# The order of a hybrid decoder layer, planned with a charge for each change of TensorE's array tiling

**Trace summary.** The page is one execution under the profiler, slowest core; times in us unless marked ns, Lnnn a source line. Parts: engine busy times, 40 slices in busy tenths (PEclk is TensorE's granted clock), DMA queues, the critical chain, the costliest instruction groups (busy, mean ns, idle before and its releaser), DMA issues.

```text
span 1768.7 us, 60653 instructions; the slowest of 8 cores (1760.3 to 1768.7 us)
## 1 busy us (share of the span) xinstructions
PE 1660.0 (94%) x23125; PEld 954.9 (54%) x23125; DVE 1142.4 (65%) x2364; ACT 1030.5 (58%) x1887; POOL 168.1 (10%) x213
## 2 busy tenths in 40 slices
PE   7898999899989999999999999999899999999998
PEld 3544555455555555555555555545456666666443
DVE  4665886677765888888989797988843222222443
ACT  4679888888876766767676766767531111111222
POOL 2000000000000001111111111110311111100000
PEclk9899999899999999999999999999999999999999
DMA  9732223022202021404040404040356565543442
GB/s 244 104 62 74 39 39 85 30 39 39 37 16 50 15 50 26 74 15 85 13 87 3 86 15 85 15 85 15 62 96 109 102 98 99 102 78 62 150 154 111
DMA packets 65857, 121.48 MB, mean 69 GB/s; under 512 B 39973, under 2 KB 40206, under 8 KB 62302
## 3 DMA queue, kind: packets, MB, share of 16 engines
q0 software_dynamic: 24512, 72.91, 25.0%
q1 hardware_dynamic: 41070, 44.70, 8.4%
HBM read 177.10 MB, written 13.47 MB: 108 GB/s over the span
## 4 chain that ended last, share of the span: by engine, by line
PE 74%; DVE 11%; issue 8%; ACT 5%; DMA 1%; DVEq 0%; ACTq 0%; SPq 0%
PE pb L1020 23%; PE pb L1236 12%; PE pb L1246 6%; PE pb L1277 6%; PE pb L949 4%; PE pb L1104 3%; PE pb L1123 3%; PE pb L1084 2%; PE pb L1110 1%; DVE s_ARENA L1802 1%; PE pb L1064 1%; PE pb L983 1%; PE pb L969 1%; PE pb L1172 1%; PE pb L1105 1%
## 5 line engine op out<-in xcount | busy, mean ns | idle before, releaser
L1020 PE MATMUL pb<-s_hTB,s_WB 128*128 128x512 bf16 x1536 | 394.8, 386 | 0.1
L1236 PE MATMUL pb<-s_hTB,s_WB 128*128 128x347 bf16 (+1 forms) x1440 | 214.8, 311 | 1.0 <-ACTq L1295 1.0
L1942 DVE TENSOR_TENSOR s_ARENA<-pb,s_ARENA 128x347 f32<-128x347 f32 (+1 forms) x96 | 49.8, 519 | 246.4 <-PE pb L1246 245.0
L1541 ACT ACTIVATE s_ARENA<-pb 128x347 f32<-128x347 f32 (+1 forms) x90 | 41.4, 461 | 283.8 <-PE pb L1236 283.8
L1020 PE MATMUL pb<-s_HA,s_WB 128*128 128x512 bf16 x768 | 197.8, 386 | 0.2 <-DVE s_shc L1676 0.2
L1020 PEld LDWEIGHTS pb<-s_hTB,s_WB 128*128 128x128 bf16 x1536 | 126.2, 99 | 126.2 <-issue 7.3
L1236 PEld LDWEIGHTS pb<-s_hTB,s_WB 128*128 128x128 bf16 x1440 | 140.7, 98 | 71.9 <-issue 1.4
L1415 ACT CAST s_ARENA<-pb 128x512 bf16<-128x512 f32 x192 | 109.9, 584 | 94.6 <-PE pb L1105 94.3
L747 POOL DMA_DIRECT2D s_WB<-w_in x106 | 57.1, 539 | 1028.9 <-PE pb L1020 424.9
L1246 PE MATMUL pb<-s_HA,s_ARENA 128*128 128x347 bf16 (+1 forms) x768 | 115.7, 311 | 0.0
L1422 ACT CAST s_ARENA<-pb 128x512 bf16<-128x512 f32 x160 | 93.7, 586 | 34.7 <-PE pb L1123 34.3
(11 more groups left out here) (268 smaller groups left out, 3388.5 us busy)
## 6 DMA issues: line engine op xcount, KB each, us to landing
s_WB<-w_in POOLq DMA_DIRECT2D x106, 512.0 KB, 6.0
s_hTB<-xprev SPq DMA_DIRECT2D x8, 1024.0 KB, 13.1
s_ARENA<-xown SPq DMA_DIRECT2D x8, 1024.0 KB, 5.2
s_hTB<-xown SPq DMA_DIRECT2D x8, 1024.0 KB, 5.3
yp<-s_hTB SPq DMA_DIRECT2D x16, 512.0 KB, 2.7
s_ARENA<-wout POOLq DMA_DIRECT2D x11, 512.0 KB, 7.3
s_ARENA<-swkv SPq DMA_DIRECT2D x8, 512.0 KB, 4.9
o_wkvs<-s_ARENA SPq DMA_DIRECT2D x8, 512.0 KB, 4.0
```

Of the source, the lines that this page charges most:

```text
L1020: i = pe.matmul(ps(key)[:, 0:PT], lhsT=wt[:, kc, :], rhs=HT[p // 2][:, kc, cols(p)], start=(kc == 0), stop=(kc == 15))
L1236: i = pe.matmul(ps(st, h)[:, 0:c.stop - c.start], lhsT=wt[:, kc, :], rhs=hTB[:, kc, c], start=(kc == 0), stop=(kc == 15))
```

**Old kernel.**

| | us |
|---|---|
| median of three runs | 1771.46 (1768.93 to 1822.88) |
| the profiled execution's own time | 1769.79 |
| its span, slowest core | 1768.7 |
| TensorE (PE) busy | 1660.0 (94%) |
| VectorE (DVE) busy | 1142.4 (65%) |
| ScalarE (ACT) busy | 1030.5 (58%) |
| GpSimd (POOL) busy | 168.1 (10%) |

**Reference program.**

```python
h = rmsnorm(x, norm_g)
z = h @ w_in
...
zs = z_sh + rwkv_mu * (z_prev - z_sh)
...
w = -jax.nn.softplus(-(w_decay0 + jnp.tanh(zw) @ w_decay_up).astype(jnp.float32)) - 0.5
decay = jnp.exp(-jnp.exp(w))
a = jax.nn.sigmoid((w_iclr0 + za @ w_iclr_up).astype(jnp.float32))
...
# wkv7_scan: per token
sa = jnp.einsum('bhvk,bhk->bhv', S, a_t)
S = S * d_t[:, :, None, :] + sa[..., None] * b_t[:, :, None, :] + v_t[..., None] * k_t[:, :, None, :]
y = jnp.einsum('bhvk,bhk->bhv', S, r_t)
...
# rg_lru: h_t = a_t h_(t-1) + sqrt(1-a_t^2) (i_t x_t)
...
merged = jax.nn.sigmoid(m_r) * y_r + jax.nn.sigmoid(m_g) * y_g
out = x + merged @ w_out
```

**Modification.** The play-through now keeps the tiling ("w" whole array, "l" for the lora step, "q" quarter tiles) that TensorE's last step had, and adds TURN, 0.11 us, to a step of another one. The durations of TensorE's steps are lowered to those between like steps. A term STAY in the rank of a step of another tiling is there, with the value 0.0. Two VectorE durations (`qa`, `po`), SWITCH (the rank's penalty for a table load on ScalarE) and AHEAD (how far a step may run ahead of the hindmost) are changed too, and every value of `LANES`. `warm` steps leave the kept tiling alone. The lines that emit instructions are the same.

```diff
 LANES = {
-    "xs": (0.764, 12.262), "z0": (-2.781, -1.592), "lora0": (-0.999, -1.67), "kk0": (-2.208, -0.713), "cl0":
-    (-1.109, -1.898), "kkr0": (-1.474, -2.38), "av0": (-2.198, -1.332), "ex0": (-1.563, -2.073), "a0": (-1.339,
...
+    "xs": (0.771, 12.396), "z0": (-2.74, -1.358), "lora0": (-1.382, -1.695), "kk0": (-1.843, -1.212), "cl0":
+    (-0.668, -2.029), "kkr0": (-1.4, -2.313), "av0": (-2.38, -1.276), "ex0": (-1.015, -1.781), "a0": (-1.166,
...
-LOAD, SWITCH = 1.29, 0.84
+LOAD, SWITCH = 1.29, 1.227
...
-            op(st, "P", 0.33, (("x", p, k // 4 if p == 0 else 3), "AD"[p < 2]), banks=[("p", 1, 1, [(st, "D")])])
+            op(st, "P", 0.225, (("x", p, k // 4 if p == 0 else 3), "AD"[p < 2]), banks=[("p", 1, 1, [(st, "D")])])
...
-                op(st, "P", 0.9 + 0.6 * len(banks) * (q == 3), (of(k, *g, q - 1), "P"), (("z24", p), "P"), banks=banks)
+                op(st, "P", 0.865 + (0.4 if samp else 0.25) * len(banks) * (q == 3), (of(k, *g, q - 1), "P"), (("z24", p), "P"), banks=banks)
...
-        op(st, "P", 0.45 if samp else 0.33, (("zl", p), "A"), banks=[("m", 2, 1, [(st, "A")])] + (
+        op(st, "P", 0.3 if samp else 0.21, (("zl", p), "A"), banks=[("m", 2, 1, [(st, "A")])] + (
...
-        pe(of("kks"), 1.16 if samp else 1.04, "D", 0.68 if samp else 0.61, (of("kk"), "A"), ring="m", n=1 + samp)
+        pe(of("kks"), 1.07 if samp else 0.94, "D", 0.68 if samp else 0.61, (of("kk"), "A"), ring="m", n=1 + samp)
...
-                pe(of("am", x, g), 0.34, "D", 0.6, (of("b2"), "D"), chain_done)
+                pe(of("am", x, g), 0.24, "D", 0.6, (of("b2"), "D"), chain_done)
...
-        pe(of("y1"), 0.36, "D", 0.6, (of("b2"), "D"), free)
-        op(of("qa"), "D", 0.34, *am1, free)
-        pe(of("lx", 0, 0), 0.36, "A", 0.48, (of("y1"), "D"), *am1)
-        pe(of("ly", 0), 0.36, "A", 0.48, (of("lx", 0, 0), "P"))
-        pe(of("tk", 0), 0.62, "A", 0.91, (of("b2"), "D"), chain_done)
-        pe(of("tk", 1), 0.62, "D", 0.67, (of("b2"), "D"), (of("sh", 2), "D"), chain_done, free)
+        pe(of("y1"), 0.26, "D", 0.6, (of("b2"), "D"), free)
+        op(of("qa"), "D", 0.5, *am1, free)
+        pe(of("lx", 0, 0), 0.26, "A", 0.48, (of("y1"), "D"), *am1)
+        pe(of("ly", 0), 0.26, "A", 0.48, (of("lx", 0, 0), "P"))
+        pe(of("tk", 0), 0.53, "A", 0.91, (of("b2"), "D"), chain_done)
+        pe(of("tk", 1), 0.53, "D", 0.67, (of("b2"), "D"), (of("sh", 2), "D"), chain_done, free)
...
-                pe(of("lx", lev, g), 0.45 if lev < 4 else 0.63, "A", 0.48, (of("ly", lev - 1), "A"), (of("lx", lev - 1, g if 2 <= lev <= 4 else 0), "A"),
+                pe(of("lx", lev, g), 0.35 if lev < 4 else 0.51, "A", 0.48, (of("ly", lev - 1), "A"), (of("lx", lev - 1, g if 2 <= lev <= 4 else 0), "A"),
...
-            op(of("h", ch), "P", 0.2, *([(of("h0"), "A"), (of("pp"), "D")] + ta if ch == 0 else [(of("h", ch - 1), "D")]),
+            op(of("h", ch), "P", 0.11, *([(of("h0"), "A"), (of("pp"), "D")] + ta if ch == 0 else [(of("h", ch - 1), "D")]),
...
-            pe(of("y"), 0.9, "A", 0, (of("h", 6), "D"), (of("rt"), "D"))
+            pe(of("y"), 0.78, "A", 0, (of("h", 6), "D"), (of("rt"), "D"))
...
-            op(of("po"), "D", 1.48, (of("pn"), "D"), (of("rs"), "D"), (of("bos"), "D"))
+            op(of("po"), "D", 1.9, (of("pn"), "D"), (of("rs"), "D"), (of("bos"), "D"))
...
-AHEAD = 1.04
+AHEAD = 1.008
 WARM = 0.5
+STAY, TURN = 0.0, 0.11
+WHOLE = {"x", "xt", "xts", "st", "z24", "z", "lz", "rg", "lg", "me", "kks", "bos", "pm", "pv", "sb", "sr"}
+
+
+def tiling(st):
+
+    return "w" if st[0] in WHOLE else "l" if st[0] == "lora" else "q"
...
     loaded = None
+    shape = None
...
                 rank = x.place + SWITCH * (x.table is not None and x.table != loaded)
+                if e == "P":
+                    rank += STAY * (tiling(x.step) != shape)
...
             if best.table is not None and best.table != loaded:
                 us, loaded = us + LOAD, best.table
+            if e == "P" and tiling(st) != shape:
+                us, shape = us + TURN, tiling(st)
```

More of the change, by code:

```diff
@@ L226, in worklist @@
             st = ("xt", p, k)
-            op(st, "P", 0.33, (("x", p, k // 4 if p == 0 else 3), "AD"[p < 2]), banks=[("p", 1, 1, [(st, "D")])])
+            op(st, "P", 0.225, (("x", p, k // 4 if p == 0 else 3), "AD"[p < 2]), banks=[("p", 1, 1, [(st, "D")])])
             op(st, "D", 0.4 + 0.2 * (p == 0), (st, "P"))
         if p == 3:
-            op(("xts", 3), "P", 0.53, (("x", 3, 4), "A"), banks=[("p", 1, 1, [(("xts", 3), "D")])])
+            op(("xts", 3), "P", 0.4, (("x", 3, 4), "A"), banks=[("p", 1, 1, [(("xts", 3), "D")])])
             op(("xts", 3), "D", 0.32, (("xts", 3), "P"))
@@ L239, in worklist @@
     for i in range(5):
-        op(("st", i), "P", 0.9, (("z24", 1), "P"), banks=[("p", 1, 1, [(("st", i), "D")])])
+        op(("st", i), "P", 0.57, (("z24", 1), "P"), banks=[("p", 1, 1, [(("st", i), "D")])])
         op(("st", i), "D", 0.3, (("st", i), "P"))
@@ L288, in worklist @@
                (("xts", 3), "D"))
-            pe(of("bos"), 1.16 if samp else 1.04, "D", 0.68 if samp else 0.61, (of("bo"), "D"), ring="m", n=1 + samp, more=[(of("sh", 2), "D"), (of("po", back=4), "D")])
+            pe(of("bos"), 1.07 if samp else 0.94, "D", 0.68 if samp else 0.61, (of("bo"), "D"), ring="m", n=1 + samp, more=[(of("sh", 2), "D"), (of("po", back=4), "D")])
         op(of("ex"), "A", 1.26, (of("cl"), "D"), done, table="E")
@@ L311, in worklist @@
             if lev < 5:
-                pe(of("ly", lev), 0.36, "A", 0.48, (of("ly", lev - 1), "A"), (of("lx", lev - 1, 0), "A"), (of("lx", lev - 1, 1), "A"),
+                pe(of("ly", lev), 0.26, "A", 0.48, (of("ly", lev - 1), "A"), (of("lx", lev - 1, 0), "A"), (of("lx", lev - 1, 1), "A"),
                    (of("lx", lev, 0), "P"), (of("lx", lev, 1), "P"))
-        pe(of("wv"), 0.36, "A", 0.48, (of("tk", 1), "D"), *[(of("am", 0, g), "D") for g in gs])
+        pe(of("wv"), 0.26, "A", 0.48, (of("tk", 1), "D"), *[(of("am", 0, g), "D") for g in gs])
         for g in range(2):
-            pe(of("ta", g), 0.34, "DA"[g == 0], (0.48, 0.6)[g], (of("lx", 5, 0), "A"), (of("wv"), "A"), chain_done, (of("ta", g - 1), "P"))
+            pe(of("ta", g), 0.24, "DA"[g == 0], (0.48, 0.6)[g], (of("lx", 5, 0), "A"), (of("wv"), "A"), chain_done, (of("ta", g - 1), "P"))
         ta = [(of("ta", 0), "A"), (of("ta", 1), "D")]
-        pe(of("pp"), 0.36, "D", 0.6, *ta, (of("tk", 0), "A"))
+        pe(of("pp"), 0.26, "D", 0.6, *ta, (of("tk", 0), "A"))
         if full:
-            pe(of("rt"), 0.36, "D", 0.6, *ta)
+            pe(of("rt"), 0.26, "D", 0.6, *ta)
         if p == 2:
@@ L334, in worklist @@
         done = [(of("lgate"), "A")]
-        op(of("lgate"), "P", 0.55 if samp else 0.46, (of("lb"), "A"), banks=[("p", 2, 1, done)] + ([("m", 2, 1, done)] if samp else []))
+        op(of("lgate"), "P", 0.55 if samp else 0.44, (of("lb"), "A"), banks=[("p", 2, 1, done)] + ([("m", 2, 1, done)] if samp else []))
         op(of("lgate"), "A", 1.48 if samp else 1.16, (of("lgate"), "P"), (of("lh", back=1), "D"), table="S")
@@ L341, in worklist @@
         if full:
-            pe(of("y"), 0.9, "A", 0, (of("h", 6), "D"), (of("rt"), "D"))
+            pe(of("y"), 0.78, "A", 0, (of("h", 6), "D"), (of("rt"), "D"))
             w[of("y"), "P"].banks = [("p", 1, 1, [(of("ye"), "A")])]
             op(of("ye"), "A", 0.48, (of("y"), "P"), (of("po", back=1), "D"))
-            pe(of("pm"), 1.16 if samp else 1.04, "D", 0.68 if samp else 0.61, (of("ye"), "A"), (of("sb", 4), "D"), ring="m", n=1 + samp)
+            pe(of("pm"), 1.07 if samp else 0.94, "D", 0.68 if samp else 0.61, (of("ye"), "A"), (of("sb", 4), "D"), ring="m", n=1 + samp)
             op(of("pm"), "A", 0.54, (of("pm"), "D"))
@@ L350, in worklist @@
             op(of("rs"), "D", 0.68 if samp else 0.6, (of("rs"), "A"))
-            pe(of("pv"), 1.16 if samp else 1.04, "A", 1.5 if samp else 1.3, (of("pm"), "A"), ring="m", n=1 + samp, table="E")
+            pe(of("pv"), 1.07 if samp else 0.94, "A", 1.5 if samp else 1.3, (of("pm"), "A"), ring="m", n=1 + samp, table="E")
             op(of("pn"), "D", 0.68, (of("pv"), "A"))
-            op(of("po"), "D", 1.48, (of("pn"), "D"), (of("rs"), "D"), (of("bos"), "D"))
+            op(of("po"), "D", 1.9, (of("pn"), "D"), (of("rs"), "D"), (of("bos"), "D"))
             done = [(of("lo"), "D")]
@@ L366, in worklist @@
                 op(st, "G", 2, (of("b2"), "A") if i == 0 else (of("sb", i - 1), "P"), (("sb", 3, hp - 1, 4), "P"), (("xts", 3), "D"))
-                op(st, "P", 0.53, (st, "G"), banks=[("p", 2, 1, [(st, "D")])])
+                op(st, "P", 0.44, (st, "G"), banks=[("p", 2, 1, [(st, "D")])])
                 op(st, "D", (2.59, 1.36, 2.8, 3.0, 2.6)[i], (st, "P"), (of("sb", i - 1), "D"), (("sy", 3, hp - 1), "S"))
```

**After the run.** Change in run time: -1.5%.

The changed kernel takes 1744.83 us (median of four runs, 1743.73 to 1916.14), against 1770.32 us of the kernel before run beside it (1768.93 to 1822.88). The ratio is 0.9853, with a 95% interval of 0.9834 to 0.9872: 25.5 us or 1.5% faster. Here and in the experiments, the long runs at the upper ends of the ranges had a lower granted clock on one die and are left out of the comparison.

A forecast was written before the change was run, and what follows sets the result against it. The prediction took the kernel to be bound by TensorE. Its terms, 6 for tiling changes + 5 for idle time + 1 for table loads - 2 for averaged durations, gave 10 us: 1761 us, range 1742 to 1777 us.

The forecast's parts named there:

- the 2% that was held likeliest: Whole kernel: time within 2% of before, chance 0.88; faster by over 2% had 0.09, slower by over 2% 0.03.
- the merge did not move: From 1330 us the order is fixed by other code, so at most the first three quarters of the span can move.
- 5 us net were allowed for TensorE's idle time: Ordered part, 200 to 1330 us: of 68.3 us idle on TensorE, a better order may win 5 us net of new waits.
- one in sixteen of 940: Ordered part: of about 940 changes of tiling, some 94 us, a better order drops one in sixteen, 6 us.
- the charge alone as moving the simulated time: Play-through: only the charge for a change of tiling moves the modelled clock, and the lanes were fitted anew to it.
- 1 us was allowed for fewer of them: ScalarE: higher SWITCH may save a few table loads of 1.28 us, counting only where ScalarE is busier; 1 us.
- the strongest way to a slower kernel: Chain steps nearer their evictions, ScalarE's x stage twice more ahead: two 4.3 us waits, as much in small ones; 1788 us.
- The forecast's last term: Ordered part: 2 us lost because the plan's durations remain averages.

**Why the prediction was wrong.**

**The direction was right, the size was not.** A gain of about 10 us was forecast (1761 us), and 25.5 us were measured (1770.32 to 1744.83 us, ratio 0.9853, 0.9834 to 0.9872). The time lies near the fast end of the forecast range of 1742 to 1777 us, and within the 2% that was held likeliest; that it still fell inside was luck, as no term of the forecast stood for what saved the most. As forecast, the merge did not move (456.3 and 456.6 us), and the whole gain lies in the part that the play-through (the simulation on the host that fixes the order) arranges.

**The step that failed: 5 us net were allowed for TensorE's idle time.** The forecast took the idle time for waits behind ScalarE that a new order lengthens as often as it shortens, and did not ask which instruction ended each wait. It fell by 23.5 us in the ordered part (98.4 to 74.9 us of idle before the merge), while busy time there fell by 2.7 us (1214.0 to 1211.3 us).

**The main cause.** The new order freed TensorE from waits for VectorE steps that are held behind a GpSimd product of 1.9 us (it spreads values of the sampled tokens for TensorE, five times per head pair). That is shown for about half of the gain. The second half of the ordered part repeats one pattern for each head pair, here called a period; five periods are alike in either order. In each of these the old order put four VectorE instructions against that product. Three of them took 2.2, 1.7 and 2.3 us in place of 0.77, 0.42 and 0.25, and TensorE waited for what followed. The new order still has three instructions held in a period, for 3.3 us in all against 5.5 us before, but TensorE waits for none of them for more than 0.5 us.

The like periods of 92.4 us became 87.7 us; over five of them 24.5 us were saved. With the product shortened to 0.29 us and the old order untouched, the kernel fell from 1771.01 to 1737.69 us and its period from 92.4 to 87.0 us; the new order with the same edit gained only 20.3 us, and its period fell from 87.7 to 85.7 us. The play-through, which knows of no holds, gives these periods 87.6 and 85.1 us, close to what the chip takes without the long product. So 3.4 of the 4.7 us per period are these collisions.

Over the whole kernel, about half of the gain goes with these collisions: the difference between the orders falls from 25.5 to 13.2 us. The other half was not isolated by a run, and its cause stays open. The traces show 7.5 us less idle in the first half, where the product doesn't run, and 1.3 us per period in the second half that stay without it, against 4.7 us more idle in the last stretch before the merge.

**Why VectorE is held.** The Trainium skill, SBUF — State Buffer, section Who interferes with whom, says that a VectorE instruction with two SBUF inputs contends with a GpSimd instruction that reads SBUF, that one in a 2-port mode (`tensor_scalar` can be one) contends with GpSimd, and that whichever issues first has the shared ports for its whole instruction. The traces fit this: of the VectorE instructions that began while the product ran, none that read PSUM was lengthened (36 before and 60 after). Of those that read only SBUF, 23 of 33 were before and 27 of 38 after, by 0.08 us or more; of those that were not, eight before and six after are `TENSOR_REDUCE`, which was never lengthened.

**The changes of tiling were mis-sized too.** It was forecast that one in sixteen of 940 would go, for 6 us. The played-through order held 1124 before and holds 1095 after, 29 fewer; at the 0.1 us of the timeline that is 3 us. In a like period they went from 88 to 86. The forecast spoke of the charge alone as moving the simulated time; the lowered durations of TensorE's steps and the two changed VectorE durations move it as well. The term STAY, which would hold back a step of another tiling, is 0.0. With the charge for a change of tiling and the lowered TensorE durations alone, the kernel took 1772.54 us in its profiled execution, and its shortest was 1768.24 us: no gain.

**What stays open.** The change also raised the list's durations for two VectorE steps (`qa` 0.34 to 0.5 us, `po` 1.48 to 1.9 us), which lie between their free time and their held time (`po` took 1.5 us from step to step when free, 2.9 us when held before and 3.3 us after). Whether this steered the fitted places to where a hold costs TensorE nothing, or the fit found them by chance, was not tried; nor were the two other settings, how far a step may run ahead and the penalty for a table load.

**Table loads gave nothing.** 1 us was allowed for fewer of them; both traces have 104, at 1283 ns. Of the strongest way to a slower kernel, longer waits behind ScalarE, the opposite came: the 4.26 us wait near 314 us vanished.

**The clock had a part, but a higher clock alone gained nothing.** It rose from 0.982 on the slowest core to 0.988, and in the like periods from 0.98 to 1.00. In each like period of the old order TensorE ran one stretch of 3.4 us at half clock (1.2 GHz, as from 968.2 to 971.6 us), 0.3 to 1.0 us after the end of a wait of 1.9 to 2.0 us behind a held VectorE step. Those stretches are part of the 8.2 us of busy time that the five periods lost. The old order without the long product has 1.00 there too, so in that order the lower clock went with the holds. The kernel with the charge alone had 0.987 to 0.993, and on its slowest core 1.00 in the like periods, where the longest wait was 1.4 us; it was no faster.

**What could have been read beforehand.** The chain of waits before showed one `TENSOR_SCALAR` of 128x64 at 2.0 to 2.4 us, once in each period of 92 us, though its shortest time is 0.25 us. The forecast's last term, 2 us lost because the list's durations remain averages, had the right suspicion and no instruction to it.

**What to carry to other kernels.**

Where an order is computed from a list of durations, compare each instruction's shortest and longest time in the trace first: one that takes 0.25 us and at times 2.3 us depends on something that the list doesn't hold. Look at what GpSimd did at that moment. And durations and the places fitted to them should be measured together, as a part alone can give nothing or a loss. Here TensorE's durations with the charge took 1772.5 us and the places 1797.1 us, against 1771.0 us before and 1744.8 us with the whole change.

**What the runs showed of the hardware.**

- Shortening a GpSimd instruction that ran for 1.9 us, 40 times in the kernel and 77.7 us in all, saved 33 us of the kernel's time though GpSimd was busy for 10% of the span. In the new order, where TensorE waits less for what is held, it saved 20 us.
- A held VectorE instruction ended by its own usual length less 0.1 to 0.2 us after GpSimd's: 0.05 to 0.06 us after it for one of 0.25 us, 0.28 for one of 0.42, 0.55 for one of 0.77, and 1.08 for one of 1.23. That fits an instruction that does its work after the product, and not one that merely runs slower beside it.
- GpSimd's issue of a DMA can hold one too. A `TENSOR_SCALAR` of 0.25 us that began inside such an issue took 0.36 us near 379 us in the old order and ended with the issue, and 2.3 us where the product followed the issue at once.
- Taking the holds away gave back more than the waits behind them. In the like periods of the old order TensorE was idle for 4.4 us and its clock was 0.98. With the product shortened it was idle for about 0.8 us, its clock was 1.00 and its busy time fell by 1.9 us a period (88.1 to 86.2 us). That isn't so in every order: with the charge alone TensorE was idle for 4.5 us in a like period, at a clock of 1.00.
